# Attention bias in a one-layer hybrid-mixer and MoE kernel: one copy of each relative-position row in DRAM, a skewed read, and reversed query order inside each block

## The diff under test

The row is written to DRAM once for each head (24 rows of 384 values, one DMA in place of three). The bias tile is read with a step of one element from partition to partition, which gives partition p the window that before belonged to partition 127 - p. To fit that, the queries of each block of 128 are held in reversed order: the q copy out of PSUM reads the tokens backwards and writes each block contiguously (in groups 1 and 2 it gathers tokens that lie four apart), the score matmul loads a contiguous block of `q_t`, and the copies of the outputs and of the softmax rows read backwards to restore the order.

```diff
--- before.py
+++ after.py
@@ -42,7 +42,6 @@
 GROUPS = ((128, 1), (512, 4), (2048, 16))
 NBK, MAX_DIST = 32, 2048
 BR = 384
-SKEW = P * (BR + 1)
 COL_Z = 3 * NH_A * HEAD_DIM
 COL_X = COL_Z + 2 * D
 COL_B = COL_X + 2 * D
@@ -251,7 +250,7 @@
         col_gb = lambda f: cols[:, 128 + f:129 + f]
         col_sn = lambda f: cols[:, 144 + f:145 + f]
 
-        rel_d = dram("rel_d", (NG * HPG * SKEW, 1))
+        rel_d = dram("rel_d", (NG * HPG * BR, 1))
         yt_d = dram("yt_d", (NSG, 4, P, SEQ))
 
         cols_in, cols_psum, cols_ready = sem("cols_in"), sem("cols_psum"), sem("cols_ready")
@@ -339,9 +338,16 @@
             v = row.rearrange("p (t i) -> p t i" if g == 0 else "p (i t) -> p t i", t=TT)
             return v if t is None else v[:, t]
 
-        def in_tiles(ap):
-
-            return ap.rearrange("p (t i) -> p t i", t=TT)
+        def turned_tiles(ap):
+
+            v = ap.rearrange("p (t i) -> p t i", t=TT)
+            return bass.AP(v.tensor, v.offset + P - 1, [list(v.ap[0]), list(v.ap[1]), [-1, P]])
+
+        def turned_tokens(row, g):
+
+            v = group_tokens(row, g)
+            (st, nt), (si, ni) = [tuple(q) for q in list(v.ap)[1:]]
+            return bass.AP(v.tensor, v.offset + si * (ni - 1), [list(v.ap[0]), [st, nt], [-si, ni]])
 
         def mixer_loads(sp):
             w_in_v = w_in.rearrange("a (k p) n -> p (a k) n", p=P)
@@ -403,12 +409,10 @@
             sp.wait_ge(rel_copied, NG)
             load_panel(2)
 
-            for g in range(NG):
-                sp.dma_start(bass.AP(rel_d.tensor, g * HPG * SKEW, [[SKEW, HPG], [BR + 1, P], [1, BR]]),
-                             bc(rowb[:, g], [(0, P), (1, BR)])).then_inc(rel_saved, 16)
+            sp.dma_start(rel_d.rearrange("(g h j) a -> h g (j a)", g=NG, h=HPG), rowb).then_inc(rel_saved, 16)
             sp.wait_ge(bias_split, 5)
             sp.dma_start(bias_d, bpart).then_inc(bias_saved, 16)
-            sp.wait_ge(rel_saved, 16 * NG)
+            sp.wait_ge(rel_saved, 16)
             sp.wait_ge(bias_saved, 16)
             sp.wait_ge(tok_zeroed, 16)
             for g in range(NG):
@@ -416,7 +420,7 @@
                 if g:
                     sp.wait_ge(s_out, HPG * g)
                 off, n = (127, 256) if g == 0 else (255, P)
-                sp.dma_start(bias_t[:, :, 0:n], bass.AP(rel_d.tensor, g * HPG * SKEW + off, [[BR, P], [SKEW, HPG], [1, n]]))\
+                sp.dma_start(bias_t[:, :, 0:n], bass.AP(rel_d.tensor, g * HPG * BR + off - (P - 1), [[1, P], [BR, HPG], [1, n]]))\
                     .then_inc(bias_in, 16)
                 for i in range(3 * g + 2, 3 * g + 5):
                     if i > 2:
@@ -607,13 +611,17 @@
                         act.wait_ge(dtw_lo, 1)
                     if name == "k" and g == 0:
                         act.wait_ge(bias_saved, 16)
-                        act.wait_ge(rel_saved, 16 * NG)
+                        act.wait_ge(rel_saved, 16)
                         act.wait_ge(tok_zeroed, 16)
                     for j in range(4):
                         wait_tile(act, name, g, j)
-                        dst = {"q": q_t[g], "k": k_t, "v": v_t}[name][:, j]
-                        scale = HEAD_DIM ** -0.5 if name == "q" else 1.0
-                        nc.scalar.activation(dst, bank[:, j], ACT.Copy, scale=scale).then_inc(act_out, 1)
+                        if name == "q":
+                            nc.scalar.activation(q_t[g][:, j].rearrange("p (t i) -> p t i", t=TT),
+                                                 turned_tokens(bank[:, j], g), ACT.Copy,
+                                                 scale=HEAD_DIM ** -0.5).then_inc(act_out, 1)
+                        else:
+                            dst = {"k": k_t, "v": v_t}[name][:, j]
+                            nc.scalar.activation(dst, bank[:, j], ACT.Copy).then_inc(act_out, 1)
                     if name == "q" and g == 0:
                         dt_copies()
 
@@ -855,7 +863,7 @@
             def outputs_back(g, hp):
 
                 dve.wait_ge(u_psum, HPG * g + 2 * hp + 2)
-                nc.vector.tensor_copy(group_tokens(q_t[g][:, hp], g), in_tiles(bank[:, hp % 2])).then_inc(u_out, 1)
+                nc.vector.tensor_copy(group_tokens(q_t[g][:, hp], g), turned_tiles(bank[:, hp % 2])).then_inc(u_out, 1)
 
             for g in range(NG):
                 for name in ("q", "k", "v"):
@@ -889,7 +897,7 @@
             for g in range(NG):
                 for kind, row in ((0, m_row), (1, d_row)):
                     dve.wait_ge(row_psum, 2 * g + kind + 1)
-                    nc.vector.tensor_copy(group_tokens(row[:, g], g), in_tiles(bank[0:HPG, 3 * kind + g]))\
+                    nc.vector.tensor_copy(group_tokens(row[:, g], g), turned_tiles(bank[0:HPG, 3 * kind + g]))\
                         .then_inc(row_out, 1)
             dve.wait_ge(row_out, 2 * NG)
             link(nc.vector.tensor_tensor(top_row, m_row[:, 0], m_row[:, 1], ALU.max))
@@ -1168,7 +1176,7 @@
                     if n >= 2:
                         pe.wait_ge(p_ready, n - 1)
                     for t in range(TT):
-                        q1 = group_tokens(q_t[g][rows, hp], g, t)
+                        q1 = q_t[g][rows, hp, P * t:P * t + P]
                         if g == 0:
                             lo_k, lo_c = (t - 1) * P, 256 * (t % 2)
                             if t == 0:
```

## What the kernel has to compute

```python
ATTN_GROUPS = ((128, 1), (512, 4), (2048, 16))     # window, dilation
h = rmsnorm(x, norm_mix)
q, k, v, z, xbc, dt_raw, gate_logits = jnp.split(h @ w_in, SPLIT_POINTS, axis=-1)
for gi, (window, dilation) in enumerate(ATTN_GROUPS):
    o, l = dilated_window_attention(q[:, :, hs], k[:, :, hs], v[:, :, hs], rel_bias[:, hs], window, dilation)
    # logits = q k / 8 + bias(relative position), masked outside the window; softmax; its lse
mix_w = jax.nn.softmax(jnp.stack(lses, axis=0), axis=0)
attn = jnp.sum(mix_w[..., None] * jnp.stack(outs, axis=0), axis=0)
x = x + (gate0 * (attn @ w_branch_attn) + gate1 * y_ssm) @ w_out
x = x + moe_ffn(rmsnorm(x, norm_ffn))              # 32 experts, top 4 of each token
out = rmsnorm(x, norm_final)
```

## Where the time went without the edit

| | before |
|---|---|
| measured, three runs | 2392.22 us median, 2387.93 to 2394.73 |
| profiled execution | span 2389.9 us (the profile keeps no other time for it) |
| TensorE matmul busy | 2147.6 us, 90% |
| TensorE weight load busy | 1671.1 us, 70% |
| VectorE busy | 1605.7 us, 67% |
| ScalarE busy | 1270.2 us, 53% |
| GpSimd busy | 204.4 us, 9% |
| DMA | 535.60 MB, mean 224 GB/s |

### Profiler output for the unedited kernel

One profiled execution on the slowest core, in us unless ns is written; L12 is line 12 of the kernel. 1 busy time (PEld: TensorE's weight loads), 2 busy tenths in 40 slices (PEclk: granted clock), 3 DMA queues, 4 the chain that ended last, 5 costly groups with the idle time before them and its releaser, 6 DMA issues.

```text
span 2389.9 us, 27225 instructions
## 1 busy us (share of the span) xinstructions
PE 2147.6 (90%) x9546; PEld 1671.1 (70%) x9546; DVE 1605.7 (67%) x1599; ACT 1270.2 (53%) x1309; POOL 204.4 (9%) x147
## 2 busy tenths in 40 slices
PE   6468999899999999983999999999999999999991
PEld 4347878477777788862777777777777777777771
DVE  4023232666666424423999999999889999989985
ACT  3023233164555423221767777777777777777761
POOL 0000000011331100003101000010101100010002
PEclk9779898699999999985999999999999999999996
DMA  6432120032222324222999999999999999999995
GB/s 177 54 105 80 36 97 1 1 123 68 75 71 88 112 100 159 98 90 92 362 345 366 358 357 354 367 369 350 356 356 365 366 348 353 364 360 354 361 340 185
DMA packets 237218, 535.60 MB, mean 224 GB/s; under 512 B 12695, under 2 KB 27447, under 8 KB 237096
## 3 DMA queue, kind: packets, MB, share of 16 engines
q1 hardware_dynamic: 223992, 490.10, 59.0%
q0 software_dynamic: 7456, 25.24, 2.9%
q10 hardware_dynamic: 5712, 19.47, 2.0%
HBM read 504.23 MB, written 30.55 MB: 224 GB/s over the span
## 4 chain that ended last, share of the span: by engine, by line
PE 47%; DVE 16%; DMA 15%; issue 9%; ACT 7%; another core or an unknown queue 3%; POOL 1%; ACTq 0%; DVEq 0%; SPq 0%; POOLq 0%
DMA raw<-in_w_dram 14%; PE bank L502 13%; PE bank L503 12%; PE bank L504 12%; DVE wlo L491 7%; ACT whi L486 4%; DVE arena L922 1%; PE bank L1209 1%; PE bank L1317 1%; PE bank L1344 1%; PE bank L1180 1%; PE bank L1245 1%; DVE t_lo L1686 1%; POOL tok_d L1450 1%
## 5 line engine op out<-in xcount | busy, mean ns | idle before, releaser
L491 DVE TENSOR_TENSOR wlo<-raw,whi 128x2048 fp32r<-128x2048 f32 x444 | 1012.9, 2294 | 407.9 <-ACT whi L486 406.8
L486 ACT ACTIVATE whi<-raw 128x2048 fp32r<-128x2048 f32 x444 | 847.6, 1915 | 282.4 <-DMA raw<-in_w_dram 167.2
L502 PE MATMUL bank<-whi,t_hi 128*128 128x512 f32 x1312 | 526.8, 402 | 77.7 <-ACT arena L616 54.1
L504 PE MATMUL bank<-whi,t_lo 128*128 128x512 f32 x1312 | 514.3, 392 | 0.0
L503 PE MATMUL bank<-wlo,t_hi 128*128 128x512 f32 x1312 | 513.9, 392 | 0.0
L502 PEld LDWEIGHTS bank<-whi,t_hi 128*128 128x128 f32 x1312 | 255.5, 195 | 152.0 <-ACT arena L616 54.5
L504 PEld LDWEIGHTS bank<-whi,t_lo 128*128 128x128 f32 x1312 | 255.3, 195 | 50.8
L503 PEld LDWEIGHTS bank<-wlo,t_hi 128*128 128x128 f32 x1312 | 255.8, 195 | 47.2 <-issue 1.0
L502 PE MATMUL bank<-t_hi,whi 128*128 128x512 f32 x608 | 243.8, 401 | 4.3 <-DVE arena L858 2.0
L503 PE MATMUL bank<-t_lo,whi 128*128 128x512 f32 x608 | 240.0, 395 | 0.0
L504 PE MATMUL bank<-t_hi,wlo 128*128 128x512 f32 x608 | 239.9, 395 | 0.0
(11 more groups left out here) (238 smaller groups left out, 2125.5 us busy)
## 6 DMA issues: line engine op xcount, KB each, us to landing
raw<-in_w_dram SPq DMA_DIRECT2D x384, 1024.0 KB, 7.4
raw<-in_w_in_dram SPq DMA_DIRECT2D x42, 1024.0 KB, 7.2
y_d<-arena ACTq DMA_DIRECT2D x32, 512.0 KB, 7.9
raw<-in_w_branch_ssm_dram SPq DMA_DIRECT2D x8, 1024.0 KB, 6.7
rel_d<-arena SPq DMA_DIRECT2D x3, 1536.0 KB
raw<-in_w_in_dram SPq DMA_DIRECT2D x8, 512.0 KB, 5.2
yt_d<-arena SPq DMA_DIRECT2D x16, 256.0 KB, 2.3
arena<-yt_d SPq DMA_DIRECT2D x4, 1024.0 KB, 6.7
```

The source lines that it names most:

```text
L486: nc.scalar.activation(whi[:, g.slot], raw[:, g.slot], ACT.Copy).then_inc(hi_done, 1)
L491: nc.vector.tensor_tensor(wlo[:, g.slot], raw[:, g.slot], whi[:, g.slot].bitcast(F32), ALU.subtract).then_inc(lo_done, 1)
L502: nc.tensor.matmul(ps, a_hi, b_hi, start=start, stop=False)
L504: return nc.tensor.matmul(ps, a_lo, b_hi, start=False, stop=stop)
```

## A guess before measuring

The prediction took an early DMA limit: the expert-bias write queued behind replicated bias writes, idling TensorE. Its sum was 2392 - 54 (idle gap) - 7 (query loads) + 1 (backward copies) = 2332 us, range 2322 to 2342.

## Measured

Faster: a run takes 2.6% less time than it did.

| | before | after |
|---|---|---|
| measured median | 2391.93 us (4 runs, 2387.93 to 2394.73) | 2327.94 us (4 runs, 2321.27 to 2337.45) |
| ratio | 1 | 0.9742, 95% interval 0.9711 to 0.9773 |
| span of the profiled execution | 2389.9 us | 2329.3 us |
| DMA bytes | 535.60 MB | 530.92 MB |

The change is 2.6% faster: 64 us by the medians, 60.6 us by the two profiled spans.

What follows compares the result with a forecast made beforehand.

Steps and rivals of the forecast that it cites:

- the whole gap of 54 us: TensorE's 54.1 us idle at the end of the k panel, before reusing the banks for v, goes whole.
- The expert-bias write nearly alone is fast: Early in the kernel, with bias traffic cut to 36 KB, even a third of its 58.1 us lands before the k panel ends.
- The shift reaches the end: Everything after the k and v panels is a dependent stream, its ring too short to run ahead, so the 54 us should persist.
- The 7 us from the query loads: Scores of groups 1 and 2: four loads a head shorter by 0.15 us, 0.6 us over 16 heads, less ScalarE waits.
- The costs that were feared: Backward, partly strided PSUM reads in q and output copies, 1 us allowed; skewed 1 MB read, tens of microseconds of slack.
- The way to the other side: Skewed read falls into single elements or holds up weight loads over 25 us per read, ending near 2405 us; slower 0.02.

## Looking back

### Why the prediction was right in its sum, and wrong in one of its terms

**The main cause: TensorE no longer stands idle for 54 us behind queued DRAM writes.** Before, ScalarE's first k copy waited until 4.7 MB of replicated rows and the expert-bias write behind them had landed, at 137.8 us; TensorE had ended the k panel at 84.3 us, and the v panel needs the banks that those copies empty. The forecast took the whole gap of 54 us as gain, and the gap went whole. Put back alone into the changed kernel, the three writes restored the gap (54.3 us) and the time: ratio 1.0006 to the kernel before. With the storage changed alone, and the queries left in their order (so that bias rows reach the wrong queries, with the same work), the kernel took 2331.7 us, against 2386.4 for the kernel before beside it; the full change had taken 2327.9 in its own series, against 2391.9. Whether the same wait could have been put later in the kernel, with the writes left as they were, was not tried.

**The expert-bias write nearly alone is fast: right, with room.** The forecast allowed it a third of its 58.1 us; it took 5.8. Even with one replicated write ahead of it (33.7 us from issue to landing) TensorE lost nothing, and the kernel took 2329.5 us. So the cost was no matter of bytes: the first third of the writes was free under the q and k panels, and the time was lost only where the last of them outlasted the k panel.

**The shift reaches the end: right.** The last v copy of group 0 starts 56.1 us earlier (162.01 to 105.96 us), the products that merge the groups 60.1 us earlier (457.55 to 397.48), and the end of the span comes 60.6 us earlier (2389.9 to 2329.3). Nothing in the state-space part or the 128 MoE steps gave it back.

**The 7 us from the query loads: wrong, and this is the step that failed.** The forecast read a strided weight load of 325 ns beside a contiguous one of 174 and took the difference off the path, 0.6 us a head over 16 heads. The loads did get shorter (mean 254 ns in group 1), but the scores hardly did. The heads of group 1 gained 0.8 us (41.7 to 40.8), and those of group 2 lost 0.5 (47.7 to 48.2). Both differences come back in the other kernels: 41.8 and 47.7 us with the queries in their old order, 41.0 and 48.2 with reversed queries and the three writes back. So the reversed order is worth some 0.3 us and not 7. By clock level, the score instructions of one head and one weight load of them:

| read with a step of four elements | 1.2 GHz level | 2.4 GHz level |
|---|---|---|
| queries and keys (before, or the storage alone) | 2.18 us, load 325 ns | 2.17 us, load 325 ns |
| keys alone (the full change) | 2.10 us, load 308 ns | 2.00 us, load 199 ns |
| neither (keys made contiguous too) | 2.00 us, load 325 ns | 1.10 us, load 187 ns |

What the forecast missed:

- The other operand, the keys, was still read with a step of four elements, and every score matmul streams it. At 2.4 GHz contiguous queries brought 0.17 us a head and contiguous keys another 0.90, and with them group 1's heads shortened by 6.8 us.
- Much of this stretch has the clock at 1.2 GHz. There the scores take 2.00 us even with both operands contiguous, so that there was little to win.
- The 174 ns were those of another load, of 128 rows, and a mean over both clock levels (216 and 140 ns in the kernel before). At the 1.2 GHz level the loads of the scores stay at 308 to 325 ns, contiguous or not.
- The rows count 64 loads for eight heads, so eight a head and not four. Eight times 325 ns is 2.6 us, more than the 2.18 us that a head's scores took: the loads overlap other work, and a shorter load does not come off the path by its full difference.

The Trainium skill, "SBUF — State Buffer", in its note on cachelines under "Door 1: The DMA port swizzle", says that SBUF is accessed in lines of 16 bytes and that each access that crosses into a new line pays; four fp32 elements are one such line. The trace agrees at the 2.4 GHz level: 2.17 against 1.10 us with both operands contiguous. What contiguous keys with strided queries would give was not tried.

**What made up for it: 1.7 us of clock that the idle gap had cost, and luck.** The forecast left the clock out. In the gap the granted clock is 0.52, which is near the 1.2 GHz level; the v panel behind it ran at a mean of 0.94 and took 24.1 us, and without the gap it runs at 1.00 and takes 22.4. That is 1.7 us that the removed wait explains: with the three writes back, the last v copy started 24.3 us after the first k copy ended its wait (138.10 to 162.43), and in every run without the gap it started within 0.7 us of 106 us. Group 0's heads were 2.5 us shorter (51.6 to 49.1) and group 2's panels 1.6 us (68.1 to 66.5), but kernels that are the same there differ as much. With one write put back, and no gap, group 0's heads took 52.4 us; group 2's panels took 68.2 us with the storage changed alone, again without the gap. So these 4 us are not shown to be the change's. That the sum of 60 us came out, by the profiled spans, is luck in this part: the gap with its clock accounts for 56 us, the reversed order for 0.3, and differences of the size of those between runs stood in for the 7 us that did not come.

**The costs that were feared: small.** ScalarE's q copies take the same 0.60 us with the backward read and the step of four, and VectorE's strided output copies 1.05 us as before. The skewed read with overlapping rows took 5.8 us against 5.6. The way to the other side, a skewed read that breaks up or crawls, did not happen.

### What to carry to other kernels

Look for the long wait before looking at instruction prices: a queued write that nobody reads soon can still hold the first copy of a stage, and then all of TensorE. Here it cost what it outlasted the work that hid it, and not its bytes. When a load and its matmul both read strided operands, look at both before pricing one. Here the time of the pair did not move with the clock (2.18 and 2.17 us), which was the sign that the array's clock did not set it, and most of what the strides cost lay with the operand that had been left strided. A shorter load is a gain only if the load paces the stretch, and its price has to be taken at the clock level of that stretch.

### What the runs showed of the hardware

The replicated writes kept half of the DMA engines' time busy: in the stretches of them the share of the 16 is 0.47 to 0.48, at 49 to 56 GB/s, in a transfer whose outermost dimension is the eight heads. The Trainium skill, "DMA: Bandwidth & Descriptors", in the section on why a DMA increments its semaphore by 16, says that the number of engines is the largest one up to 16 that divides the slowest dimension of both sides; for eight heads that is eight, and the trace agrees. The weight loads, over 128 partitions, reach 381 to 387 GB/s in the slices just behind these writes.

The clock in group 0's heads differs between kernels with the same TensorE work there. These are the last stretches of it in the full change and in the kernel with contiguous keys, whose edit does not touch group 0's scores:

```profile
135.00:156.00 21.00, 14.75 (x108) 12.26 (x107) 8.86 (x17) 11.97 (x30) 0.00 (x0) 1.00 0.38 125
```

```profile
135.00:160.00 25.00, 19.20 (x114) 16.07 (x112) 9.09 (x18) 12.72 (x30) 0.00 (x0) 0.80 0.33 106
```

The clock is 1.00 in one and 0.80 in the other, and the heads take 49.1 and 53.2 us; with one write put back they took 52.4, with the storage alone 48.6. Each kernel was profiled once, so what decides between the two is not shown. Here such a stage, with many short waits, differed by some 4 us that the edits do not explain, as much as the whole effect of a small change, and a single profiled run can't price such a change by its span.
